# Token tile 0 of the norms scaled on ScalarE, tile 1 on two engines, and the first unit after a norm taken chunk by chunk

**Profiler page.** One profiled execution on the slowest core, in us unless ns is written; L12 is line 12 of the kernel. 1 busy time (PEld: TensorE's weight loads), 2 busy tenths in 40 slices (PEclk: granted clock), 3 DMA queues, 4 the chain that ended last, 5 costly groups with the idle time before them and its releaser, 6 DMA issues.

```text
span 3142.2 us, 42567 instructions
## 1 busy us (share of the span) xinstructions
PE 3015.3 (96%) x17368; PEld 2082.8 (66%) x17368; DVE 1566.0 (50%) x2551; ACT 1071.4 (34%) x1514; POOL 224.5 (7%) x262
## 2 busy tenths in 40 slices
PE   6999999999998989999999998999999999999998
PEld 5985444444443964444444445998879989897898
DVE  6764334444443673322234224557765555578554
ACT  3432222222223552222222224335543343464433
POOL 0300111111110001111111110000000000000000
PEclk9989999999999989999999999999999999999999
DMA  9836689999995537787879875554345555445453
GB/s 340 240 141 266 258 332 370 360 384 367 368 361 210 178 121 281 296 314 308 327 307 355 322 295 188 188 187 160 136 162 186 187 182 187 165 143 187 154 188 107
DMA packets 274332, 770.43 MB, mean 245 GB/s; under 512 B 36929, under 2 KB 186577, under 8 KB 210929
## 3 DMA queue, kind: packets, MB, share of 16 engines
q1 hardware_dynamic: 236016, 715.17, 61.6%
q0 software_dynamic: 29232, 45.43, 4.2%
q10 hardware_dynamic: 8912, 7.40, 0.8%
HBM read 924.08 MB, written 1.05 MB: 294 GB/s over the span
## 4 chain that ended last, share of the span: by engine, by line
PE 88%; DVE 7%; ACT 3%; issue 1%; DMA 1%; DVEq 0%; ACTq 0%
PE G L1421 21%; PE U L1441 6%; PE B L1441 5%; PE G L1207 5%; PE G L1208 5%; PE G L1209 5%; PE U L1207 4%; PE U L1208 4%; PE U L1209 4%; PE Y L1207 4%; PE Y L1208 4%; PE Y L1209 4%; PE Y L1452 2%; PE Y L1451 2%; PE M L1401 2%; PE U L1401 1%
## 5 line engine op out<-in xcount | busy, mean ns | idle before, releaser
L1796 DVE TENSOR_TENSOR part_lo<-ring,part_hi 128x2048 fp32r<-128x2048 f32 x240 | 547.8, 2288 | 389.8 <-ACT part_hi L868 388.1
L1421 PE MATMUL G<-wide,gathered 128*64 128x512 f32 x2368 | 680.9, 595 | 0.0
L868 ACT ACTIVATE part_hi<-ring 128x2048 fp32r<-128x2048 f32 x240 | 459.4, 1915 | 492.0 <-PE Y L1209 288.4
L1421 PEld LDWEIGHTS G<-wide,gathered 128*64 128x64 f32 x2368 | 207.4, 137 | 257.7 <-issue 257.7
L1421 PE MATMUL G<-arena,gathered 128*64 128x512 f32 x704 | 312.4, 596 | 0.0
L1207 PE MATMUL G<-h_hi,part_hi 128*128 128x256 f32 x1024 | 296.6, 290 | 10.9 <-DVE h_lo L1844 10.9
L1208 PE MATMUL G<-h_lo,part_hi 128*128 128x256 f32 x1024 | 295.1, 288 | 0.0
L1209 PE MATMUL G<-h_hi,part_lo 128*128 128x256 f32 x1024 | 294.7, 288 | 0.0
L1207 PE MATMUL U<-h_hi,part_hi 128*128 128x256 f32 x1024 | 289.8, 283 | 0.4 <-ACT arena L1158 0.3
L1208 PE MATMUL U<-h_lo,part_hi 128*128 128x256 f32 x1024 | 289.5, 283 | 0.0
L1209 PE MATMUL U<-h_hi,part_lo 128*128 128x256 f32 x1024 | 289.4, 283 | 0.0
(11 more groups left out here) (482 smaller groups left out, 5361.9 us busy)
## 6 DMA issues: line engine op xcount, KB each, us to landing
ring<-in_ffn_w_up_dram SPq DMA_DIRECT2D x88, 1024.0 KB, 5.3
arena<-in_moe_w_down_dram SPq DMA_DIRECT2D x86, 1024.0 KB, 7.3
wide<-in_moe_w_gate_dram SPq DMA_DIRECT2D x84, 1024.0 KB, 7.0
wide<-in_moe_w_up_dram SPq DMA_DIRECT2D x84, 1024.0 KB, 9.3
arena<-in_moe_w_gate_dram SPq DMA_DIRECT2D x44, 1024.0 KB
arena<-in_moe_w_up_dram SPq DMA_DIRECT2D x44, 1024.0 KB
ring<-in_ffn_w_down_dram SPq DMA_DIRECT2D x44, 1024.0 KB, 4.8
wide<-in_moe_w_down_dram SPq DMA_DIRECT2D x42, 1024.0 KB, 8.0
```

The source lines that it names most:

```text
L868: eng.activation(part_hi[:, n % SPLIT, :], ring[:, slot, :], ACT.Copy).then_inc(hi_ready, 1)
L1421: last = mm(bank["G"][rows], lhsT=gathered[p // 2 % 2][:, k, at:at + SLOTS], rhs=units[tile][:, :, k, :], start=(k == 0), stop=(k == K - 1 ...
L1796: eng.tensor_tensor(part_lo[:, n % SPLIT, :], ring[:, slot, :], part_hi[:, n % SPLIT, :].bitcast(F32), ALU.subtract).then_inc(lo_ready, 1)
```

**Old kernel.**

| what | value |
|---|---|
| median time, 3 runs | 3142.77 us |
| time of the profiled execution | 3143.91 us |
| its span | 3142.2 us |
| TensorE busy | 3015.3 us (96%) |
| VectorE busy | 1566.0 us (50%) |
| ScalarE busy | 1071.4 us (34%) |
| TensorE's part in the chain that ended last | 88% |
| mean granted TensorE clock | 0.98 |

**Reference program.**

```python
def rmsnorm_2(x, g):
    var = jnp.mean(xf * xf, axis=-1, keepdims=True)
    return xf * lax.rsqrt(var + EPS) * g

def swiglu_ffn(h, w_up, w_down):
    a, b = jnp.split(h @ w_up, 2, axis=-1)
    return (jax.nn.silu(a) * b) @ w_down
...
    for l in range(2):
        x = x + 0.5 * swiglu_ffn(rmsnorm_2(x, norm_ffn1[l]), ffn1_w_up[l], ffn1_w_down[l])
        x = x + hybrid_mixer(rmsnorm_2(x, norm_mix[l]), ...)
        x = x + 0.5 * swiglu_ffn(rmsnorm_2(x, norm_ffn2[l]), ffn2_w_up[l], ffn2_w_down[l])
    return rmsnorm_2(x, final_norm)
```

**Modification.** The reciprocal stays on VectorE. What is scaled by it is told by a table, `SCALED_BY`, by norm and token tile: "D" is VectorE, "A" is ScalarE, "DA" is half of the features on each. Tile 0 goes to ScalarE, ahead of its last square, in norms 1, 3 and 6 to 10; tile 1 goes to both engines in norms 1, 3 and 5 to 10. For the six gained norms (5 to 10) the turned chunks lie in B, M and bank Y (free by then) and no longer in G and U, and the first unit adds up both halves of its columns at once, chunk by chunk, one half in G and one in U. The second unit goes to bank B. The readers of the first two units follow suit (two instructions on ScalarE for the first unit). The load of the root's table on ScalarE moves ahead, to right after the last silu or sigmoid of the stage before. The bookkeeping of the banks is left out here, and so are the readers in the mixer.

```diff
@@ -67,6 +67,7 @@
 HALVES = ((0, 0), (0, 1), (1, 0), (1, 1))
 HALVES_OF = {n: ((0, 0), (1, 0), (0, 1), (1, 1)) if NORMS[n] in ("moe0", "moe1") else HALVES for n in range(len(NORMS))}
 GAINED_NORMS = [n for n in range(5, len(NORMS) - 1)]
+SCALED_BY = {0: ("D", "D"), 2: ("D", "A"), 5: ("D", "DA"), **{n: ("A", "DA") for n in (1, 3, 6, 7, 8, 9, 10)}}
 TURNED = [n for n in range(len(NORMS)) if NORMS[n] not in ("moe1", "ffn2_1")]
...
@@ -436,6 +449,15 @@
         over_down = wide[:, RING + 1, :]
         over_wide = [wide[:, RING + 2 + 2 * i:RING + 4 + 2 * i, :] for i in range(2)]
+        def turned_chunk(n, k):
+
+            if n not in GAINED_NORMS:
+                return bank["GUBM"[k // 2]][:, k % 2, :]
+            if k % 4 < 2:
+                return bank["BM"[k % 4]][:, k // 4, :]
+            at = HALF * (k % 4 - 2) + S * (k // 4)
+            return Y[:, 0, at:at + S]
+
         def quarter(v, j):
             return v[:, j // 2, (j % 2) * HALF:(j % 2 + 1) * HALF]
...
@@ -874,8 +898,15 @@
                 if table:
                     root_table()
+                def scale(t, cs):
+                    eng.wait_ge(root_over, TT * n + t + 1)
+                    eng.activation(scaled[:, t, cs], x[:, t, cs], ACT.Identity, scale=rms[:, t:t + 1]).then_inc(scaled_act, 1)
+
+                by = SCALED_BY.get(n, ("", ""))
                 seen = [0, 0]
                 for i, (t, half) in enumerate(HALVES_OF[n]):
+                    if i == 3 and by[0] == "A":
+                        scale(0, slice(0, D))
                     if n == 0:
                         eng.wait_ge(x_in, 16)
                     else:
...
@@ -892,16 +923,18 @@
                         eng.activation(rms[:, t:t + 1], total, ACT.Sqrt, bias=half_square[:, t:t + 1], scale=1.0 / D)\
                            .then_inc(rms_ready, 1)
                     seen[t] += 1
+                if "A" in by[1]:
+                    scale(1, slice(HALF, D) if "D" in by[1] else slice(0, D))
             def gained_out(n, gain):
+                i = GAINED_NORMS.index(n)
                 for k in range(K):
-                    bk = "GUBM"[k % 4]
                     if k < 4:
-                        wait_full(eng, bk, "norm_" + NORMS[n])
+                        eng.wait_ge(bank_turned, 4 * i + k + 1)
                     else:
-                        eng.wait_ge(lo_early, 4 * GAINED_NORMS.index(n) + k - 3)
-                    eng.activation(h_hi[:, k, :], bank[bk][:, k // 4, :], ACT.Identity, scale=gain[:, k:k + 1]).then_inc(out_round, 1)
+                        eng.wait_ge(lo_early, 6 * i + k - 3)
+                    eng.activation(h_hi[:, k, :], turned_chunk(n, k), ACT.Identity, scale=gain[:, k:k + 1]).then_inc(out_round, 1)
             def norm_out(n, outs, coefs=0):
...
@@ -965,8 +998,17 @@
             def silu_group(key, n, turn=0):
                 wait_done(eng, b.at["unit", key] + max(3 * n - 1, 0), turn)
-                eng.wait_ge(drained["U"], turn * GROUPS_PER_TURN + (b.at["U", key] + n))
-                eng.activation(silu, bank["G"][:], ACT.Silu).then_inc(drained["G"], 1)
+                if n == 1:
+                    wait_drained(eng, "B", "up0_" + key)
+                elif n:
+                    eng.wait_ge(drained["U"], turn * GROUPS_PER_TURN + (b.at["U", key] + n))
+                if n == 0:
+                    for c, bk in enumerate("GU"):
+                        eng.activation(silu[:, c, :], bank[bk][:, 0, :], ACT.Silu).then_inc(drained[bk], 1)
+                else:
+                    eng.activation(silu, bank["G"][:], ACT.Silu).then_inc(drained["G"], 1)
+                if n == FF_UNITS - 1:
+                    root_table()
                 next_hi(2 if n == 0 else 3, turn)
             def swiglu(key, groups):
...
@@ -1183,14 +1228,15 @@
                 for j in range(4):
                     last = eng.activation(quarter(glru, j), quarter(Y, j), ACT.Sigmoid)
                 last.then_inc(drained["Y"], 1)
+                root_table()
                 next_hi(POOL_UNITS + LRU_UNITS + 4 - 1)
-                norm_squares(7 + 3 * l)
+                norm_squares(7 + 3 * l, False)
                 if l == LAYERS - 1:
                     eng.dma_start(final_row, A["final_norm_2"].partition_broadcast(P)).then_inc(final_in, 16)
                 gained_out(7 + 3 * l, gains[:, 9 + l])
                 next_hi()
                 swiglu(f"ffn2_{l}", FF_UNITS)
-            norm_squares(11)
+            norm_squares(11, False)
         @block.tensor
...
@@ -1215,17 +1261,27 @@
                 for c in range(2):
                     cs = slice(c, None, 2) if stride2 else slice(c * P, (c + 1) * P)
                     for k in range(K):
-                        if isinstance(ready, str) and c == 0:
-                            if k < 4:
-                                eng.wait_ge(lo_early, 4 * GAINED_NORMS.index(NORMS.index(ready)) + k + 1)
-                            else:
-                                wait_drained(eng, "GUBM"[k - 4], "norm_" + ready)
-                        elif ready is not None and c == 0:
+                        if ready is not None and c == 0:
                             eng.wait_ge(h_ready, ready + k // 2 + 1)
                         last = exact(bank[bk][:, c, :], [v[:, k, cs] for v in u], (hi[:, k, :], lo[:, k, :]),
                                      k == 0, k == K - 1)
                     if c == 0 and between is not None:
                         between()
+                last.then_inc(unit_done, 1)
+
+            def first_up(parts, stride2, norm):
+
+                u = [view_a(p) for p in parts]
+                at = 6 * GAINED_NORMS.index(NORMS.index(norm))
+                for k in range(K):
+                    if k in (4, 5):
+                        wait_drained(eng, "BM"[k - 4], "norm_" + norm)
+                    else:
+                        eng.wait_ge(lo_early, at + (k + 1 if k < 4 else k - 1))
+                    for c, bk in enumerate("GU"):
+                        cs = slice(c, None, 2) if stride2 else slice(c * P, (c + 1) * P)
+                        last = exact(bank[bk][:, 0, :], [v[:, k, cs] for v in u], (h_hi[:, k, :], h_lo[:, k, :]),
+                                     k == 0, k == K - 1)
                 last.then_inc(unit_done, 1)
             def rows_matmuls(parts, bk, bias=None, ready=None, h_parts=(h_hi, h_lo)):
...
@@ -1272,27 +1328,37 @@
             def norm_turn(n):
-                i = TURNED.index(n)
                 for t in range(TT):
-                    eng.wait_ge(scaled_ready, TT * i + t + 1)
-                    for q, bk in enumerate("GUBM"):
-                        if t == 0:
+                    if "D" in SCALED_BY[n][t]:
+                        eng.wait_ge(scaled_ready, scaled_count(n, t, "D"))
+                    if "A" in SCALED_BY[n][t]:
+                        eng.wait_ge(scaled_act, scaled_count(n, t, "A"))
+                    for q in range(4):
+                        bk = ("BM", "GUBM")[n not in GAINED_NORMS][q:q + 1]
+                        if t == 0 and bk:
                             wait_free(eng, bk, "norm_" + NORMS[n])
                         for c in range(2):
                             k = 4 * c + q if n in GAINED_NORMS else 2 * q + c
-                            last = eng.transpose(bank[bk][:, c, t * P:(t + 1) * P], scaled[:, t, k::K], ident[:])
+                            last = eng.transpose(turned_chunk(n, k)[:, t * P:(t + 1) * P], scaled[:, t, k::K], ident[:])
                         if t == 1:
-                            last.then_inc(filled[bk], 1)
+                            last.then_inc(bank_turned if n in GAINED_NORMS else filled[bk], 1)
             def swiglu(key, groups, ready):
                 unit0 = b.at["unit", key]
-                def up_part(n, turn=0, rdy=None):
+                def up_first():
+                    for bk in "GU":
+                        wait_free(eng, bk, key)
+                    first_up(wait_unit(unit0), True, ready)
+                    wait_free(eng, "B", "up0_" + key)
+                    up_matmuls(wait_unit(unit0 + 1), "B", True)
+
+                def up_part(n, turn=0):
                     for q, bk in enumerate("GU"):
-                        parts = wait_unit(unit0 + max(3 * n - 1, 0) + q, turn)
+                        parts = wait_unit(unit0 + 3 * n - 1 + q, turn)
                         wait_free(eng, bk, key, turn * GROUPS_PER_TURN + n)
-                        up_matmuls(parts, bk, True, rdy if q == 0 else None)
+                        up_matmuls(parts, bk, True)
                 def down_part(n, turn=0, end=False):
                     parts = wait_unit(unit0 + 3 * n + 4 - end * 2, turn)
...
@@ -1832,18 +1905,20 @@
                 for t in tiles:
                     eng.wait_ge(rms_ready, TT * n + t + 1)
                     eng.reciprocal(rms[:, t:t + 1], rms[:, t:t + 1]).then_inc(root_over, 1)
```

(62 more changed lines are left out.)

**Forecast.** TensorE was taken to bound the kernel, idle at six gained norms; 10.0 us from earlier starts and 1.5 us from scaling and table load gave 3142.8 - 11.5 = 3131.3 us, predicted as 3131, between 3125 and 3138.

**Effect.** New time over old: 0.9934, so faster.

The changed kernel takes 3122.23 us (median of 4 runs, 3119.24 to 3126.31), the one before 3142.12 us beside it (4 runs, 3140.84 to 3145.83). The ratio is 0.9934, 95% interval 0.9921 to 0.9948: 19.9 us less, where 11.5 us were forecast. The profiled execution took 3119.24 us, its span is 3117.7 us and the mean granted clock 0.987 (0.98 before).

The account below looks back on a forecast made before the run.

Parts of the forecast that it names:

- Bank G as what held the first matmul: At six gained norms the first matmul waits for VectorE's read of chunk 4; freeing G starts it 1.67 us earlier, 10.0 us.
- TensorE wouldn't run dry: In the first unit chunks come every 0.42 us and TensorE needs 0.72 us for each, so it stays fed.
- Scaling and the earlier table load: At the head of each norm, moved scaling, halved tile 1 and earlier table load bring 0.2 us, 1.5 us in all.
- The clock stays as it is: The first unit begins at half rate; an earlier start brings the full rate back as much earlier, so no clock term.
- The way to end slower: Interleaved chunks keep TensorE at half rate one more unit per norm: 28.8 us, giving 3160 us; slower by over 0.2%: 0.04.

**Why the prediction was right or wrong.**

The main cause of the 19.9 us is the early start of the first unit at six norms. It comes from the bank: the first unit no longer adds up in a bank that still holds turned chunks of its own input. It pays twice: in the profiled executions the first matmul comes 10.15 us earlier in sum, and the shorter idle time costs less of TensorE's clock, which gives another 8.15 us in the same six units (a unit is 48 matmuls). With one wait put back that delays only this start, the full change took 3142.11 us, the same as before (ratio 0.9996, 0.9986 to 1.0005).

- Bank G as what held the first matmul. The prediction said that the first unit waited for VectorE's read of chunk 4 because it adds up in the bank that holds it, and gave 1.67 us a norm, 10.0 us. Right: the times from the end of the stage before to the first matmul summed to 49.26 us before and 39.11 after, and to 40.12 with the banks and the chunk order changed alone. The Trainium skill, "PSUM — Partial Sum Buffer", section "Summary: rules for kernel authors", asks that PSUM be read in another bank than the one that a matmul writes; by that rule the wait had to be there as long as chunk 4 lay in G. The traces show the wait, 10.9 us in six times before and 1.3 us after; none shows the two accesses at once.
- TensorE wouldn't run dry in the chunk-by-chunk unit. Right: at norms 5 and 8, where the clock didn't dip in the unit, it took 5.84 us after, as long as a unit in the old order took when the idle time ahead of it was filled (5.83 or 5.84 us), and waits for weights stayed at 7.8 us (7.7 before).
- Scaling and the earlier table load bring 1.5 us, 0.2 us a norm. Not shown as time: tile 1 was ready 0.10 to 0.15 us earlier at norms 6 to 10 (3.53 us behind the stage before and not 3.63 to 3.68), and a whole tile took ScalarE 1.13 us where 1.1 was estimated, but the scaling and table loads put alone on the kernel before took 3143.46 us against 3143.41. The sum of the prediction is loose here too: 0.2 us at each of the six norms is 1.2 us, and 1.6 us at all eight whose second tile is halved.
- "The clock stays as it is ... an earlier start brings the full rate back as much earlier." This is the step that failed. It priced the clock at zero by moving the half-rate stretch along with the start. What was off is the length of that stretch. At norm 10 the granted clock in the third 4 us after the stage before was 0.50 before and 1.00 after; at norm 8 it never fell after. The six units took 45.93 us before and 37.78 after, so the term was 8.15 us and not 0. It is most of the 9.1 us by which the forecast of 3131.3 us missed the measured 3122.23. The starts, forecast at 11.5 us with bank and scaling, gave 10.15. The two measured terms make 18.3 us; the medians differ by 19.9 us and the spans of the two profiled executions by 24.5, of which 6.2 us lie outside the six hand-overs and aren't put down to the change.
- That the idle time ahead, and not the unit itself, sets this term is shown by the kernel before with 16 matmuls on the identity put into the idle time of each of the six norms: its units start no earlier, take 35.0 us in sum, and it runs in 3130.35 us, 13.1 us less. So about 45.93 - 35.0 = 10.9 us of the old time was clock lost in the six units, and 2.8 us of it are still lost after the change.
- The way to end slower, one more unit at half rate for the interleaved chunks, didn't come: the unit after is faster at each norm.

The trace of the kernel before held the hint: the unit of norm 10 began at half rate and ran so for 27 matmuls. The missing question was what TensorE had done before the clock fell. In the 8 us behind the last stage at norm 10 it was busy for 1.49 + 2.48 = 3.97 us before, 1.64 + 4.00 = 5.64 us after, and 1.64 + 1.83 = 3.47 us with the start delayed again. The Trainium skill, "TensorE: Matmul & The Clock Gate", section "Part 1: The HAM clock gate", says that the lower of two rates is the default and that activity releases it. By that rule a change that fills idle time gets back clock as well as time, and the traces agree: the kernel with the idle time filled was busy for 7.04 of those 8 us and kept 1.00. The busy time of such a stretch doesn't settle it alone, though: after the change norm 8, with 1.64 + 3.51 = 5.15 us busy, kept 1.00, while norm 10, with 5.64 us, dipped to 0.61 in its second 4 us.

What stays open: the banks and the chunk order alone took 3127.68 us and the full change 3122.23 us (ratios to the kernel before 0.9949 and 0.9934), though scaling and table loads alone brought nothing. The intervals (0.9933 to 0.9966 and 0.9921 to 0.9948) overlap, so whether scaling and table loads are worth something once bank G is free wasn't separated. With the banks and the order alone the six units took 41.42 us, 3.6 us more than after the full change, though they started only 1.0 us later in sum.

**What to carry to other kernels.**

Where TensorE waits at a hand-over and the clock rows show less than 1.00 behind it, price a shorter wait twice: the wait itself, and the half-rate matmuls that follow it. What the second is worth isn't fixed: with the full change it was 8.15 us of clock on 10.15 us of start, with the banks and the chunk order alone 4.5 us on 9.1. A cheap test tells how much clock there is to win (10.9 us here): fill the wait with matmuls that nobody reads and see what the next unit takes. And look at which bank the first product adds up in; it needs to be none of those that its own inputs are still being read from.

**What the runs showed of the hardware.**

TensorE at norm 10 before, cut at its waits, from the end of the stage before (stretch, its length, busy us and instructions of TensorE, granted clock, DMA share and GB/s):

```profile
2936.15:2937.16 1.01, 0.00 (x0) 1.00 0.00 0
2937.16:2938.33 1.17, 1.16 (x8) 1.00 0.00 0
2938.33:2939.83 1.50, 0.00 (x1) 0.79 0.16 33
2939.83:2941.80 1.97, 1.97 (x8) 0.50 0.71 241
2941.80:2943.32 1.52, 0.00 (x0) 0.50 0.00 0
2943.32:2949.22 5.90, 5.90 (x28) 0.50 0.14 40
```

No single wait was longer than 1.52 us. The granted clock fell inside the second one, after a wait of 1.01 us and 1.17 us of turning, and stayed at 0.50 for the first 27 matmuls of the unit (x28 counts the next one too, which begins just before the end). The third wait, the one that the change removes here, came with the clock already at 0.50. With it gone the half rate that follows is shorter: after the change 1.00 is back before the third stretch of 4 us. Matmuls on the identity, whose results nothing reads, kept it at 1.00 at norms 6 to 10 when they filled the three waits. The loss varies from norm to norm in one execution with nearly the same idle time: with start times of 6.86 and 6.82 us, the units of norms 8 and 7 before took 8.34 and 7.10 us. One norm in one trace is therefore a poor measure of it; the sum over six, or the time, is a better one.
